# Wider token groups, half-depth granules and a float32 sample path in the input projection of a hybrid decoder kernel

## The diff under test

The token part goes in four groups of 512 (q), 396, 396 (kv and window) and 512 (hi) columns, each in two granules that hold half of the 8 chunks, so that five PSUM banks stay open over a group. Only the four prompt tiles use three float32r matmuls; the 64 samples are made from the raw float32 weights and a float32 copy of their gained input (`xs`), 64 tokens stationary, with the two halves of a group's columns going to partitions 0 to 63 and 64 to 127 of one bank. A raw granule is now also held until the samples' matmuls have read it. The squares for the head norms are made in one ScalarE instruction for all of q or of a key and summed by VectorE; VectorE, not GpSimd, scales q, all tiles at once, and norms and rotates each key for all tiles at once.

```diff
+WKV = (C_HQ - C_KV) // 2
...
-            TOK = ([(q_tok, C_Q + j * GW, GW, j) for j in range(2)] + [(kvw_tok, C_KV + j * GWX, GWX, j) for j in range(3)]
-                   + [(hi_tok, C_HI + j * GW, GW, j) for j in range(2)])
+            KH = KC // 2
+            TOK = [(q_tok[:, :, :], C_Q, 512), (kvw_tok[:, :, 0:WKV], C_KV, WKV), (kvw_tok[:, :, WKV:2 * WKV], C_KV + WKV, WKV),
+                   (hi_tok[:, :, :], C_HI, 512)]
             ktok = [kv_tok[:, :, 256:384], win_tok[:, :, 0:128]]
-            G1 = ([(c + j * GW, GW) for j in range(2) for c in (C_HF, C_HQ, C_HG)]
-                  + [(c, w) for _, c, w, _ in TOK])
+            G1 = ([(c + j * GW, GW, 0, KC) for j in range(2) for c in (C_HF, C_HQ, C_HG)]
+                  + [(c, w, h * KH, KH) for _, c, w in TOK for h in range(2)])
             NG1F = 6
             NF = NG1F * 4
-            NTOK = len(TOK) * TT
             HACT = 16
             PB = 6
-            def units_before(i):
-                return 4 * i if i <= NG1F else NF + TT * (i - NG1F)
+            def flat(i):
+                return G1[i][1] * G1[i][3] // KC
+            def half_granule(tiles, i):
+                w = G1[i][1]
+                return tiles[i % 2][:, 0:KH * w].rearrange("p (c n) -> p c n", c=KH)
             proj_scope = ExitStack()
-            cut = cutter(proj_scope.enter_context(nc.sbuf_tensor(f"qk_{l}", [P, 316], F32)))
-            qkr, kn, rot = cut(60), cut(P), [cut(HD) for _ in range(2)]
+            qkr = proj_scope.enter_context(nc.sbuf_tensor(f"qk_{l}", [P, 60], F32))
+            xs = hi_tok[:, NT, :].rearrange("p (c n) -> p c n", c=KC)
+            q2 = OT_[:, 0:TT * 512]
+            k2 = [OT_[:, TT * (512 + b * P):TT * (512 + (b + 1) * P)] for b in range(2)]
+            kn = OT_[:, TT * 768:TT * 896]
+            rot = [OT_[:, i * TT * HD:(i + 1) * TT * HD] for i in range(2)]
...
+            def factors_of_head(r, g):
+                n = r.shape[1]
+                return bc(r, HD), gain[:, g * HD:(g + 1) * HD].unsqueeze(1).to_broadcast([P, n, HD])
...
-                    for i, (c, w) in enumerate(G1):
+                    for i, (c, w, k, n) in enumerate(G1):
                         if i < 2:
                             continue
-                        load_granule(sp, S1, i, granule_of_projection(l, c, w))
+                        if i >= 3:
+                            sp.wait_ge(sem("p_w_lo"), i - 2)
+                        if i - 2 >= NG1F:
+                            sp.wait_ge(sem("p_s_read"), i - 2 - NG1F + 1)
+                        dst = S1.granule(S1.raw, i, w) if n == KC else half_granule(S1.raw, i)
+                        sp.dma_start(dst, granule_of_projection(l, c, w)[:, k:k + n]).then_inc(S1.landed[i % 2], 16)
...
-                        if i == 10:
-                            pool.wait_ge(sem("gain_loaded"), 48)
-                            pool.wait_ge(sem("q_rstd"), 2)
-                            for t in range(TT):
-                                scaled(pool, "pool_done", q_tok[:, t], q_tok[:, t], qkr[:, t * NH:(t + 1) * NH], NH, 0)
+                    for i in range(1, NG1):
+                        split_lo(pool, S1, i, flat(i))
...
-                    for n in range(NTOK):
-                        u = NF + n
-                        i, t = NG1F + n // TT, n % TT
+                    for i in range(NG1F, NG1):
+                        G, half = divmod(i - NG1F, 2)
                         w = G1[i][1]
+                        wh, wl, raw = (half_granule(x, i) for x in (S1.wh, S1.wl, S1.raw))
+                        m = w // 2
                         pe.wait_ge(sem("p_w_lo"), i)
-                        pe.wait_ge(sem("proj_kept"), u - PB + 1)
-                        tok = slice(t * P, (t + 1) * P) if t < NT else slice(N - P, N)
-                        wh, wl = S1.granule(S1.wh, i, w), S1.granule(S1.wl, i, w)
-                        out = bank[2 + u % PB][:, 0:w]
-                        for c in range(KC):
-                            pe.matmul(out, S1.ah[:, c, tok], wh[:, c, :], start=(c == 0), stop=False)
-                            pe.matmul(out, S1.ah[:, c, tok], wl[:, c, :], start=False, stop=False)
-                            ins = pe.matmul(out, S1.al[:, c, tok], wh[:, c, :], start=False, stop=(c == KC - 1))
-                        ins.then_inc(sem("p_done"), 1)
+                        if i == NG1F:
+                            pe.wait_ge(sem("xs_made"), 1)
+                        u = NF + TT * G
+                        out = bank[2 + u % PB]
+                        if half == 0:
+                            pe.wait_ge(sem("proj_kept"), u - PB + 1)
+                        for c in range(KH):
+                            k = half * KH + c
+                            for v in range(2):
+                                ins = pe.matmul(out[v * NS:(v + 1) * NS, 0:m], xs[:, k, :], raw[:, c, v * m:(v + 1) * m],
+                                                start=(k == 0), stop=(k == KC - 1), skip_group_check=True)
+                        ins.then_inc(sem("p_s_read"), 1)
+                        for t in range(NT):
+                            u = NF + TT * G + 1 + t
+                            out = bank[2 + u % PB][:, 0:w]
+                            if half == 0:
+                                pe.wait_ge(sem("proj_kept"), u - PB + 1)
+                            for c in range(KH):
+                                k, tok = half * KH + c, slice(t * P, (t + 1) * P)
+                                pe.matmul(out, S1.ah[:, k, tok], wh[:, c, :], start=(k == 0), stop=False)
+                                pe.matmul(out, S1.ah[:, k, tok], wl[:, c, :], start=False, stop=False)
+                                ins = pe.matmul(out, S1.al[:, k, tok], wh[:, c, :], start=False, stop=(k == KC - 1))
+                            if half:
+                                ins.then_inc(sem("p_done"), 1)
+                        if half == 0:
+                            ins.then_inc(sem("p_half"), 1)
...
+                        if i + 2 >= NG1:
+                            return
+                        G, half = divmod(i - NG1F, 2)
+                        if i >= NG1F and half == 0:
+                            act.wait_ge(sem("p_half"), G + 1)
+                        split_hi(act, S1, i + 2, flat(i + 2), 4 * (i + 1) if i < NG1F else NF + NT * (G + half))
...
-                    def keep_tokens(n):
-                        i, t = n // TT, n % TT
-                        u = NF + n
-                        dst, _, w, j = TOK[i]
-                        r = rows_of(t)
-                        act.wait_ge(sem("p_done"), u + 1)
-                        src = bank[2 + u % PB][P - r:P, 0:w]
-                        if dst is q_tok:
-                            out = dst[0:r, t, :].rearrange("p (g v d) -> p g v d", g=NG, v=NKV)[:, :, j]
-                            src = src.rearrange("p (g d) -> p g d", g=NG)
+                    def keep_tokens(G, x):
+                        u, t = NF + TT * G + x, (x - 1) % TT
+                        dst, _, w = TOK[G]
+                        if x:
+                            act.wait_ge(sem("p_done"), NF + NT * G + x)
                         else:
-                            out = dst[0:r, t, j * w:(j + 1) * w]
-                        ins = act.activation(out, src, ACT.Copy, scale=rtok[P - r:P, t:t + 1])
-                        if dst is q_tok:
-                            for g in range(NG):
-                                x, junk = (bank[2 + u % PB][P - r:P, y + g * HD:y + (g + 1) * HD] for y in (0, GW))
-                                ins = act.activation(junk, x, ACT.Square, scale=rtok[P - r:P, t:t + 1],
-                                                     accum_out=qkr[0:r, t * NH + g * NKV + j:t * NH + g * NKV + j + 1])
+                            act.wait_ge(sem("p_s_read"), 2 * G + 2)
+                        src = bank[2 + u % PB]
+                        if t < NT:
+                            parts = [(dst[:, t, :], src[:, 0:w], rtok[:, t:t + 1])]
+                        else:
+                            m = w // 2
+                            parts = [(dst[0:NS, t, v * m:(v + 1) * m], src[v * NS:(v + 1) * NS, 0:m],
+                                      rtok[v * NS:(v + 1) * NS, t:t + 1]) for v in range(2)]
+                        for v, (out, x, r) in enumerate(parts):
+                            if G == 0:
+                                out = dst[0:out.shape[0], t, :].rearrange("p (g v d) -> p v g d", g=NG, v=NKV)
+                                if t < NT:
+                                    x = x.rearrange("p (v g d) -> p v g d", g=NG, v=NKV)
+                                else:
+                                    out, x = out[:, v], x.rearrange("p (g d) -> p g d", g=NG)
+                            ins = act.activation(out, x, ACT.Copy, scale=r)
                         ins.then_inc(sem("proj_kept"), 1)
```

(127 more changed lines are left out.)

## The program it belongs to

```python
D_MODEL, BATCH, SEQ, DEPTH, DEC_BATCH, DEC_SEQ = 1024, 1, 512, 2, 8, 8
for l in range(DEPTH):
    h = rms_norm(x, attn_norm_g[l])
    (q, k_cmp, v_cmp, k_slc, v_slc, k_win, v_win, gate_pre,
     hq, hf, hi, hg) = split_proj(h @ w_in[l])
    q = rms_norm(q.reshape(B, T, NSA_HEADS, HEAD_DIM), q_norm_g[l])
    q_rot = rope(q, pos)
    k_slc = rope(rms_norm(kv_heads(k_slc), k_norm_g[l, 1]), pos)
    k_win = rope(rms_norm(kv_heads(k_win), k_norm_g[l, 2]), pos)
    ...
    o_nsa = nsa_attention(...)
    o_hg, s_fin = hgrn2(hq, hf, hi, hg, lb_all[l], s0, hg_norm_g[l])
    x = x + jnp.concatenate([o_nsa, o_hg], axis=-1) @ w_out[l]
    h2 = rms_norm(x, mlp_norm_g[l])
    x = x + jnp.square(jax.nn.relu(h2 @ w_up[l])) @ w_down[l]
```

## Where the time went without the edit

| what | value |
|---|---|
| time, median of 3 runs | 2008.5 us (2007.06 to 2011.19) |
| the profiled execution | 2014.35 us, span 2012.6 us |
| mean granted TensorE clock | 0.973 |
| TensorE matmul (PE) busy | 1888.8 us, 94% |
| VectorE (DVE) busy | 1144.3 us, 57% |
| ScalarE (ACT) busy | 834.7 us, 41% |
| GpSimd (POOL) busy | 695.1 us, 35% |

### Profiler output for the unedited kernel

The page is one execution under the profiler, slowest core; times in us unless marked ns, Lnnn a source line. Parts: engine busy times, 40 slices in busy tenths (PEclk is TensorE's granted clock), DMA queues, the critical chain, the costliest instruction groups (busy, mean ns, idle before and its releaser), DMA issues. The chain is left out here.

```text
span 2012.6 us, 38688 instructions
## 1 busy us (share of the span) xinstructions
PE 1888.8 (94%) x15661; PEld 1773.1 (88%) x15661; DVE 1144.3 (57%) x1949; ACT 834.7 (41%) x1811; POOL 695.1 (35%) x470
## 2 busy tenths in 40 slices
PE   6999889998699999999999997999988999999999
PEld 6999656987499999999989994669976999999998
DVE  4589667554335545455537887765544454555454
ACT  4595256443444232323245933664435331313131
POOL 2325435240033333333333444452301333333331
PEclk8999889999899999999999998999999999999999
DMA  5221520434432222222222205204255222222222
GB/s 158 85 66 42 160 61 25 116 96 119 114 84 85 84 84 85 85 84 85 84 66 85 65 22 167 70 25 111 85 158 116 85 84 84 83 86 74 88 73 67
DMA packets 202175, 175.80 MB, mean 87 GB/s; under 512 B 11356, under 2 KB 199566, under 8 KB 201870
## 3 DMA queue, kind: packets, MB, share of 16 engines
q1 hardware_dynamic: 201890, 173.30, 28.6%
q10 hardware_dynamic: 108, 0.03, 0.0%
HBM read 162.67 MB, written 10.62 MB: 86 GB/s over the span
## 5 line engine op out<-in xcount | busy, mean ns | idle before, releaser
L418 POOL TENSOR_TENSOR WX<-RAW,WX 128x2048 fp32r<-128x2048 f32 (+1 forms) x46 | 215.8, 4691 | 346.5 <-ACT WX L414 346.5
L418 POOL TENSOR_TENSOR m_wl<-RAW,m_wh 128x2048 fp32r<-128x2048 f32 x36 | 166.1, 4615 | 302.3 <-ACT m_wh L414 302.3
L2447 DVE TENSOR_TENSOR sq<-sq 128x288 f32<-128x288 f32 x128 | 157.1, 1232 | 196.6 <-ACT sq L2413 196.6
L428 PE MATMUL bank<-UH,m_wh 128*128 128x288 f32 x640 | 188.8, 295 | 0.0
L430 PE MATMUL bank<-UH,m_wl 128*128 128x288 f32 x640 | 188.6, 295 | 0.0
L429 PE MATMUL bank<-UL,m_wh 128*128 128x288 f32 x640 | 188.5, 295 | 0.0
L430 PE MATMUL bank<-UH,WX 128*128 128x288 f32 x576 | 169.8, 295 | 0.0
L428 PE MATMUL bank<-UH,WX 128*128 128x288 f32 x576 | 169.7, 295 | 0.0
L429 PE MATMUL bank<-UL,WX 128*128 128x288 f32 x576 | 169.6, 294 | 0.0
L2466 DVE TENSOR_TENSOR OT<-bank,rstd 128x288 f32<-128x288 f32 x128 | 58.2, 455 | 184.9 <-PE bank L430 184.9
L2469 DVE TENSOR_TENSOR XT<-XT,OT 128x288 f32<-128x288 f32 x128 | 157.1, 1228 | 4.4
(11 more groups left out here) (390 smaller groups left out, 5827.2 us busy)
## 6 DMA issues: line engine op xcount, KB each, us to landing
RAW<-in_w_up SPq DMA_DIRECT2D x32, 1024.0 KB, 5.5
RAW<-in_w_down SPq DMA_DIRECT2D x32, 1024.0 KB, 5.1
RAW<-in_w_in SPq DMA_DIRECT2D x20, 1024.0 KB, 5.2
R<-in_cache_nsa_kv SPq DMA_DIRECT2D x128, 64.0 KB
HT<-in_cache_nsa_kv SPq DMA_DIRECT2D x128, 64.0 KB, 2.6
RAW<-in_w_in SPq DMA_DIRECT2D x6, 1056.0 KB, 5.0
R<-in_cache_nsa_kv SPq DMA_DIRECT2D x48, 128.0 KB, 2.3
out<-R SPq DMA_DIRECT2D x10, 512.0 KB, 4.7
```

The lines of the kernel that those rows point to most:

```text
L418: eng.tensor_tensor(S.granule(S.wl, i, w), S.granule(S.raw, i, w), S.granule(S.wh, i, w).bitcast(F32), ALU.subtract).then_inc(sem(S.name + ...
L428: pe.matmul(out, wh[:, c, cols], ah[:, c, n], start=(c == 0), stop=False)
L2447: dve.tensor_tensor(relu[n % 4], relu[n % 4], relu[n % 4], ALU.mult).then_inc(sem("relu_squared"), 1)
```

## Expected

TensorE's own time in the projection's token part was the bound: 90 to 93 us in place of 102, some 10 us less a layer, with 1 us taken off for new waits; two layers give about 20 us, so 1988 us, range 1978 to 2002.

## Timing with the edit

Faster: a run takes 1.1% less time than it did.

The kernel after the change took 1988.2 us (1984.45 to 1990.07, 4 runs) beside 2009.85 us before: a ratio of 0.9889, interval 0.9868 to 0.9911. Measured again on another chip it took 1987.0 us, ratio 0.9905 (0.9878 to 0.9932). The forecast was 1988 us, in 1978 to 2002.

What follows compares the result with a forecast made beforehand.

Steps and rivals of the forecast that it cites:

- TensorE is the limit: In the projection TensorE sets the pace, busy 20.00 of 20 us in most stretches; the stage ends almost 6 us after VectorE.
- A price by columns: Token matmuls on TensorE: 0.44 ns per further column, 4 to 10 ns fixed; 512 columns 224 to 233 ns, 396 176 to 181.
- the prompt: Projection's four prompt tiles: 4 x 24 x 2 x (224 + 176) ns, 77 us a layer.
- The samples: Projection's 64 float32 matmuls run together in 32 pairs, about 470 ns for 256 columns, 370 for 198: 13.5 us a layer.
- Waits for weights: Token part: some 2 us of gaps before; 1 us taken off for new waits, as granules of 10 to 12 us leave less room.
- The rival that was named: Projection: paired samples don't overlap and granules wait for GpSimd's low parts, 2 us for each of 8: 2020 us; slower 0.08.
- VectorE's tail: VectorE's work behind the projection's gates falls from 30 us of small steps to some 20 of long ones, ending before TensorE.

## Afterwards

### Why the prediction was right

The forecast, 1988 us and some 10 us less in each layer's projection, was right in time and in its main reason, and wrong in some of its terms. That it met the time to the microsecond was luck: it had the projection's gain too large and a gain outside it not at all.

**The main cause.** TensorE sets the end of the projection, and its time there fell: from the first matmul of the stage to the first of the next, each layer takes 176.8 us in place of 185.0, 16.4 us over both layers, out of 19 to 22 us measured. By TensorE's busy time in the token part of layer one, the samples' new form is the largest piece (4.5 us a layer), then the wider matmuls (2.4 us); idle time fell by 1.2 us. Before, the samples had a fifth tile of 128 tokens (64 of them prompt tokens computed a second time) with three float32r matmuls per chunk; after, the samples have float32 matmuls of 64 tokens whose two column halves run side by side. With only the samples put back as before the kernel took 1999.7 us in place of 1988 and each layer's projection 180.5 us. So by time the samples bring 3.7 us a layer, less than by busy time because a wait of 1.0 us comes with them, and the rest of the change 4.5 us. With the two halves in the same columns of the array it took 2009.4 us, no better than before, each half 450 ns where a pair had taken 470, and 188.0 us for each layer's projection.

**TensorE is the limit: right.** In the kernel before, leaving out all head norms took 31.7 us of VectorE's work out of a layer's token part and shortened the stage by 3.0 us. After the change VectorE ends at 193.86 us of the span and the last eviction at 200.43.

**A price by columns, 0.44 ns each and 4 to 10 ns fixed: right in form, used at its low end.** The forecast took 224 and 176 ns for 512 and 396 columns, where its own price gives at least 229 and 178; 231 and 180 were measured, so the prompt took 79 us and not 77. It was forecast to fall by 3 us a layer. TensorE's busy time fell by 2.4 us with wide groups and the old sample tile (101.17 to 98.77 us), which is for five tiles, some 1.9 us for the prompt's four; it gives some 7 ns fixed and 0.44 ns a column. The line doesn't hold for narrow matmuls: at 198 columns one passed every 112 ns, where it says 94.

**The samples: right in kind, too cheap in the forecast.** The term was 13.5 us a layer in place of about 20. The pairs took the 470 ns that had been scaled from a similar form in the attention stage. What was left out is going over between the paired float32 and the float32r matmuls, 0.19 us a granule, 1.5 us a layer, so the part costs about 15 us and fell by some 5 us, not 6.5. The Trainium skill, "TensorE: Matmul & The Clock Gate", section "Part 3: Packing small matmuls — row/col tiling", says that small matmuls in different tiles of the array run concurrently, with the tile's column set by where the output starts in PSUM. The trace agrees: 470 ns for two halves whose outputs start 64 partitions apart, 450 ns for each of two that start at the same one.

**Waits for weights: about right.** Some 2.4 us of waits a layer behind GpSimd's scaling of q went and 1.0 us came back; the forecast had 2 and 1. It laid the new wait to the shorter granules, but with the same granules and the old sample tile it didn't show. The rival that was named, unpaired samples and 2 us of waits for each of 8 granules, was priced at 2020 us; 13.5 and 16 us more in each layer make some 2045. Neither came: the pairs overlapped, and one wait of 1.0 us showed.

**VectorE's tail: this step failed.** It was to shrink from 30 us to some 20. It took 30 us again (163.8 to 193.9 us against 173.5 to 203.6 before) and ended earlier only because it began 10 us earlier. The two steps that scale q over 2560 columns took 6.17 and 7.13 us. Each met a running GpSimd instruction: one started at 169.84 us, GpSimd ended at 173.33, and it ended 2.7 us after that, at 176.01; the other started at 176.04, GpSimd ended at 180.50, and it ended 2.7 us later, at 183.17. So 8 us of the 13.3 were spent shut out. In the kernel with only the samples put back as before, GpSimd stood idle when the second of these steps began, and it took 2.83 us in place of 7.13. The Trainium skill, "SBUF — State Buffer", section "Who interferes with whom", says that a VectorE instruction with two SBUF inputs contends with a GpSimd instruction that reads SBUF, over a port pair that only one of them can hold; these times agree. The 30 us of small steps before weren't all work either: two of them ran 4.54 and 4.74 us beside GpSimd where their like took 0.2 to 0.3. Without the 8 us the tail would have been some 22 us, near the forecast; they cost nothing because it is off the path.

**What the sum didn't hold.** 3 to 5 us of the gain lie outside the projection. In both traces of the kernel before, TensorE stood for 7.1 and 5.3 us in the sample attention of layer one without waiting for a semaphore, in both of the kernel after for 1.5 and 1.0 us. The difference, 4 to 6 us, is of the size that is missing. Two traces of each aren't enough to call it the change's effect, and the kernel before without its head norms had no such wait either, with the old projection in place. In the six traces that have the wait, TensorE went on 1.3 to 1.5 us after a 16 KB transfer of the instruction queue had ended; that it waited for instructions fits, but its cause stays open. The forecast of 20 us met the total because the samples' and the prompt's gains were together some 2.5 us too large in each layer and this was not counted at all.

### What to carry to other kernels

A partly filled token tile is worth a look when TensorE sets the pace: a tile computed twice costs its full columns, and 64 tokens can be paired in two column blocks, at 470 ns a pair of 256 columns in float32 here. Check the pairing by the spacing of starts, since the same matmuls in the same columns took nearly twice as long and lost the whole gain. Wide matmuls win little over 256 columns (some 7 ns for each one less), but cutting below that is dear: 198 columns cost 112 ns, nearly what 256 do.

### What was not expected of the hardware

- A matmul with 128 new weight columns passed every 112 ns at 198 columns, where the line through the wider ones says 94, and every 120 ns at 256.
- Going over between paired float32 matmuls of 64 stationary columns and float32r matmuls of 128 cost some 0.1 us each way; which of the two differences costs it was not separated.
- A VectorE step of two SBUF inputs that starts during a GpSimd instruction takes the rest of that plus its own time: 6.17 and 7.13 us, where 2.7 us passed after GpSimd's end and the same step took 2.83 us beside an idle GpSimd.
- TensorE stood 5 to 7 us in one run of matmuls, at the same line in both traces of the kernel before, with the DMA engines 97% busy in the first and no semaphore to wait for; it went on 1.4 and 1.5 us after an instruction-queue transfer ended. Not explained.
